# A triangular inverse in 64x64 tiles instead of 128x128, with the gates squashed earlier

## What was changed

Levels 0 to 4 work on the two 64x64 diagonal blocks of each head alone: X keeps them as 64 columns, and each product becomes two matmuls of 64x64 on the partitions 0 to 63 and 64 to 127. The turn back has 64-wide weights and ScalarE copies its result in two halves. The sixth level forms only the block off the diagonal. The first product of the next level is issued before the second product of the last chunk. ScalarE squashes both gates after levels 0 and 1 and loads the next table there, splits two weight blocks one level later, and takes the high part of the gated attention in level 4. GpSimd gates ahead of its two weight splits.

```diff
-            return ap.rearrange("p (o i) -> p o i", o=1).to_broadcast([P, 4, P])
+        def each(ap, n=P):
+            return ap.rearrange("p (o i) -> p o i", o=1).to_broadcast([P, 4, n])
+        HALF = (slice(0, 64), slice(64, 128))
+        def blocks(ap):
+            return ap[:, 0:256].rearrange("p (h i) -> p h i", h=4)
...
+            pool.wait_ge(S["gate_silu"], 1)
+            for p in range(4):
+                pool.tensor_tensor(qk_att[:, p, :], qk_att[:, p, :], gate[:, p, :], ALU.mult).then_inc(S["att_mix"], 1)
             lo(N_S1)
             lo(N_S1 + 1)
-            pool.wait_ge(S["gate_silu"], 2)
-            for p in range(4):
-                pool.tensor_tensor(qk_att[:, p, :], qk_att[:, p, :], gate[:, p, :], ALU.mult).then_inc(S["att_mix"], 1)
...
-                for h in range(DN_H):
-                    mm = pe.matmul(bank[c % 2][:, h * P:(h + 1) * P], AT[:, c, h, :], X[:, c, h, :], start=True, stop=True)
+                for h, g in product(range(DN_H), range(2)):
+                    o = slice(h * 64, h * 64 + 64)
+                    if l < N_LVL - 1:
+                        mm = pe.matmul(bank[c % 2][HALF[g], o], AT[HALF[g], c, h, HALF[g]], X[HALF[g], c, h, 0:64], start=True, stop=True)
+                    elif g == 0:
+                        mm = pe.matmul(bank[c % 2][HALF[1], o], AT[HALF[0], c, h, HALF[1]], X[HALF[0], c, h, 0:64], start=True, stop=True)
...
-                        mm = pe.matmul(bank[2 + c % 2][:, h * P:(h + 1) * P], XT[:, c, h, :], P1[:, c, h, :], start=True, stop=True)
+                        for r in HALF:
+                            mm = pe.matmul(bank[2 + c % 2][r, o], XT[r, c, h, r], P1[r, c, h, 0:64], start=True, stop=True)
...
-                        mm = pe.matmul(bank[4 + c % 2][:, h * P:(h + 1) * P], P1[:, c, h, :], XT[:, c, h, :], start=True, stop=True)
+                        mm = pe.matmul(bank[4 + c % 2][HALF[0], o], P1[HALF[1], c, h, 0:64], XT[HALF[1], c, h, HALF[1]], start=True, stop=True)
...
-                    mm = pe.transpose(bank[4 + c % 2][:, h * P:(h + 1) * P], X[:, c, h, :], ident)
+                    mm = pe.transpose(bank[4 + c % 2][HALF[0], h * P:(h + 1) * P], X[:, c, h, 0:64], ident)
...
             for l in range(N_LVL):
-                if l >= 1:
-                    prod1(l, 0)
                 for c in range(TT):
                     if c + 1 < TT:
                         prod1(l, c + 1)
+                    elif l + 1 < N_LVL:
+                        prod1(l + 1, 0)
                     prod2(l, c)
...
-                    act.activation(XT[:, c], four(bank[4 + c % 2][:, :]), ACT.Copy).then_inc(S["dn_xtc"], 1)
+                    for r in HALF:
+                        ins = act.activation(XT[r, c, :, r], four(bank[4 + c % 2][HALF[0], :])[:, :, r], ACT.Copy)
+                    ins.then_inc(S["dn_xtc"], 1)
                     if c % 2 == 1 and l < 4:
                         ada_loads(ADA_DN + 2 * l + c // 2 + 3)
-                if l in (1, 2):
-                    hi(N_S1 + l - 1)
+                    if l == 4:
+                        act.wait_ge(S["att_mix"], c + 1)
+                        act.activation(hh[:, 4 + c, :], qk_att[:, c, :], ACT.Copy).then_inc(S["att_hi"], 1)
+                if l == 0:
+                    evac(act, 32)
+                    act.activation(gate[:, :, :], gate[:, :, :], ACT.Silu).then_inc(S["gate_silu"], 1)
                 if l == 1:
                     act.activation(zs[:, :, :], zs[:, :, :], ACT.Silu).then_inc(S["gate_silu"], 1)
-                if l == 3:
-                    evac(act, 32)
-                    act.activation(gate[:, :, :], gate[:, :, :], ACT.Silu).then_inc(S["gate_silu"], 1)
...
+                    act.preload_act_table_set("natural_log_exp_and_others")
+                if l in (2, 3):
+                    hi(N_S1 + l - 2)
...
-                dve.tensor_copy(X[:, c], four(bank[4][:, :])).then_inc(S["dn_x"], 1)
+                for r in HALF:
+                    ins = dve.tensor_copy(X[r, c, :, 0:64], four(bank[4][r, :])[:, :, r])
+                ins.then_inc(S["dn_x"], 1)
...
-                dve.tensor_tensor(P1[:, c], four(bank[c % 2][:, :]), each(m(C_LVL + l)), ALU.mult).then_inc(S["dn_p1s"], 1)
+                if l < N_LVL - 1:
+                    ins = dve.tensor_tensor(P1[:, c, :, 0:64], blocks(bank[c % 2]), each(m(C_LVL + l)[:, 0:64], 64), ALU.mult)
+                else:
+                    ins = dve.tensor_copy(P1[HALF[1], c, :, 0:64], blocks(bank[c % 2][HALF[1], :]))
+                ins.then_inc(S["dn_p1s"], 1)
...
-                    dve.tensor_tensor(X[:, c], X[:, c], four(bank[2 + c % 2][:, :]), ALU.subtract).then_inc(S["dn_upd"], 1)
+                    dve.tensor_tensor(X[:, c, :, 0:64], X[:, c, :, 0:64], blocks(bank[2 + c % 2]), ALU.subtract).then_inc(S["dn_upd"], 1)
...
-                    dve.tensor_tensor(XT[:, c], XT[:, c], four(bank[4 + c % 2][:, :]), ALU.subtract).then_inc(S["dn_upd"], 1)
+                    off = XT[HALF[0], c, :, HALF[1]]
+                    dve.tensor_tensor(off, off, blocks(bank[4 + c % 2][HALF[0], :]), ALU.subtract).then_inc(S["dn_upd"], 1)
```

More of the change, by code:

```diff
@@ L77, in constants @@
     c[:, C_NMT0] = -1.0 * merge(1).T
-    for n in range(N_LVL):
-        c[:, C_LVL + n] = merge(2 << n)
+    for n in range(N_LVL - 1):
+        c[:, C_LVL + n, 0:64] = np.tile(merge(2 << n)[0:64, 0:64], (2, 1))
     d = i - (np.arange(SEQ)[None, :] - 3 * P)
@@ L286, in turned @@
             return ap.rearrange("p (h i) -> p h i", h=4)[:, :, ::-1]
-        def each(ap):
-            return ap.rearrange("p (o i) -> p o i", o=1).to_broadcast([P, 4, P])
+        def each(ap, n=P):
[3 more added lines that the diff above has]
+            return ap[:, 0:256].rearrange("p (h i) -> p h i", h=4)
         class Signals(dict):
@@ L2040, in update @@
                 if l < N_LVL - 1:
-                    dve.tensor_tensor(X[:, c], X[:, c], four(bank[2 + c % 2][:, :]), ALU.subtract).then_inc(S["dn_upd"], 1)
+                    dve.tensor_tensor(X[:, c, :, 0:64], X[:, c, :, 0:64], blocks(bank[2 + c % 2]), ALU.subtract).then_inc(S["dn_upd"], 1)
                 else:
-                    dve.tensor_tensor(XT[:, c], XT[:, c], four(bank[4 + c % 2][:, :]), ALU.subtract).then_inc(S["dn_upd"], 1)
+                    off = XT[HALF[0], c, :, HALF[1]]
+                    dve.tensor_tensor(off, off, blocks(bank[4 + c % 2][HALF[0], :]), ALU.subtract).then_inc(S["dn_upd"], 1)
+            masked(0, 0)
             for l in range(N_LVL):
-                masked(l, 0)
                 for c in range(TT):
@@ L2049, in _ @@
                         masked(l, c + 1)
+                    elif l + 1 < N_LVL:
+                        masked(l + 1, 0)
                     update(l, c)
@@ L2060, in _ @@
             dve.wait_ge(S["dn_u"], 4)
-            dve.wait_ge(S["gate_silu"], 1)
+            dve.wait_ge(S["gate_silu"], 2)
             for c in range(TT + 2):
```

## The computation

```python
CHUNK = 64
    tril_strict = np.tril(np.ones((CHUNK, CHUNK), dtype=bool), -1)
    ...
    a_mat = jnp.where(tril_strict, jnp.einsum('bhnid,bhnjd->bhnij', kb, kc) * decay, 0.0)
    l_mat = a_mat + jnp.eye(CHUNK, dtype=a_mat.dtype)
    u = lax.linalg.triangular_solve(l_mat, vc * bc[..., None], left_side=True, lower=True, unit_diagonal=True)
    w = lax.linalg.triangular_solve(l_mat, kb * jnp.exp(gc)[..., None], left_side=True, lower=True, unit_diagonal=True)
    ...
    y_dn = deltanet_branch(qkv_dn, z_dn, b_dn, a_dn, conv_w, a_log, dt_bias, dn_norm_w)
    y_att = dilated_attention_branch(qkv_att, gate_att, q_norm_w, k_norm_w, rel_bias)
    mixed = jnp.concatenate([y_dn, y_att], axis=-1).astype(x.dtype)
    return x + mixed @ w_out
```

## Baseline

| | |
|---|---|
| time, median of 3 | 1152.38 us (1150.73 to 1155.16) |
| profiled execution | 1154.81 us, span 1153.0 us |
| TensorE busy, weight loads busy | 1116.3 us (97%), 898.4 us (78%) |
| VectorE, ScalarE, GpSimd busy | 639.5, 467.3, 488.4 us |
| the chain that ended last | TensorE 91%, VectorE 4%, ScalarE 2% |
| granted TensorE clock, mean | 0.993 of full speed |

### Profiler output for the unedited kernel

One profiled execution on the slowest core, in us unless ns is written; L12 is line 12 of the kernel. 1 busy time (PEld: TensorE's weight loads), 2 busy tenths in 40 slices (PEclk: granted clock), 3 DMA queues, 4 the chain that ended last, 5 costly groups with the idle time before them and its releaser, 6 DMA issues.

```text
span 1153.0 us, 15332 instructions
## 1 busy us (share of the span) xinstructions
PE 1116.3 (97%) x5588; PEld 898.4 (78%) x5588; DVE 639.5 (55%) x1249; ACT 467.3 (41%) x786; POOL 488.4 (42%) x373
## 2 busy tenths in 40 slices
PE   7999999999999999999999989999999999999997
PEld 6777777777997777777777767878888888888886
DVE  4266888666764685777767856487433333310003
ACT  6354443465444345544425545435322322311124
POOL 5533323364251445233323315543655455454442
PEclk9999999989999999999999999999999999999999
DMA  8677565300330333444312212443333333322211
GB/s 178 148 174 149 131 137 136 103 28 1 119 101 1 96 114 105 138 147 147 128 38 73 74 37 82 147 128 83 109 93 89 109 83 99 109 87 95 109 38 73
DMA packets 114800, 116.33 MB, mean 101 GB/s; under 512 B 4817, under 2 KB 97191, under 8 KB 114740
## 3 DMA queue, kind: packets, MB, share of 16 engines
q1 hardware_dynamic: 99952, 88.68, 28.0%
q10 hardware_dynamic: 14212, 26.13, 7.0%
q0 software_dynamic: 576, 0.73, 0.2%
HBM read 113.41 MB, written 2.12 MB: 100 GB/s over the span
## 4 chain that ended last, share of the span: by engine, by line
PE 91%; DVE 4%; ACT 2%; DMA 1%; issue 1%; SPq 0%; POOL 0%; DVEq 0%; ACTq 0%; POOLq 0%
PE bank L684 25%; PE bank L686 24%; PE bank L685 24%; PE bank L874 2%; PE bank L900 2%; PE bank L881 2%; PE bank L1036 1%; PE bank L971 1%; DMA raw<-w_in 1%; PE bank L1051 1%; PE bank L822 1%; ACT whi L1299 1%; PE bank L721 0%; PE bank L929 0%; PE bank L940 0%
## 5 line engine op out<-in xcount | busy, mean ns | idle before, releaser
L480 POOL TENSOR_TENSOR wlo<-raw,whi 128x512 fp32r<-128x512 f32 x312 | 427.0, 1400 | 585.8 <-ACT whi L1299 585.8
L684 PE MATMUL bank<-h_hi,whi 128*128 128x512 f32 x952 | 383.1, 402 | 2.8 <-DVE att_gate L1959 1.4
L686 PE MATMUL bank<-h_hi,wlo 128*128 128x512 f32 x952 | 372.8, 392 | 0.0
L685 PE MATMUL bank<-h_lo,whi 128*128 128x512 f32 x952 | 372.8, 392 | 0.0
L684 PEld LDWEIGHTS bank<-h_hi,whi 128*128 128x128 f32 x952 | 180.4, 190 | 54.2 <-issue 14.8
L1299 ACT ACTIVATE whi<-raw 128x2048 fp32r<-128x2048 f32 (+1 forms) x79 | 150.3, 1902 | 167.8 <-PE bank L686 153.5
L686 PEld LDWEIGHTS bank<-h_hi,wlo 128*128 128x128 f32 x952 | 179.7, 189 | 38.7
L685 PEld LDWEIGHTS bank<-h_lo,whi 128*128 128x128 f32 x952 | 179.9, 189 | 35.9 <-issue 1.5
L1425 ACT ACTIVATE pT_a<-bank 128x256 f32<-128x256 f32 (+3 forms) x80 | 32.5, 406 | 185.0 <-PE bank L881 184.7
L1829 DVE SCALAR_TENSOR_TENSOR ada_acc<-ada_w,small,ada_acc 128x512 f32<-128x512 f32 x84 | 70.9, 844 | 1.3 <-DMA ada_w<-w_ada 1.0
L686 PE MATMUL bank<-ffn_hi,wlo 128*128 (+1 forms) x176 | 69.5, 395 | 0.0
(11 more groups left out here) (372 smaller groups left out, 1568.0 us busy)
## 6 DMA issues: line engine op xcount, KB each, us to landing
raw<-w_in SPq DMA_DIRECT2D x66, 512.0 KB, 5.8
ada_w<-w_ada ACTq DMA_DIRECT2D x96, 256.0 KB, 2.8
raw<-w_up SPq DMA_DIRECT2D x44, 512.0 KB, 4.6
raw<-w_down SPq DMA_DIRECT2D x22, 512.0 KB, 3.7
raw<-w_out SPq DMA_DIRECT2D x16, 512.0 KB, 4.5
x_tok<-x SPq DMA_DIRECT2D x4, 512.0 KB, 5.5
toe<-bias_rows SPq DMA_DIRECT2D x8, 256.0 KB, 13.3
raw<-w_branch_swa SPq DMA_DIRECT2D x4, 512.0 KB, 3.5
```

Source lines behind the costliest of these rows:

```text
L480: pool.tensor_tensor(wlo[s][:, c], raw[s][:, c], whi[s][:, c].bitcast(F32), ALU.subtract)\
L684: pe.matmul(ps, wh, h_hi, start=start, stop=False)
L685: pe.matmul(ps, wh, h_lo, start=False, stop=False)
L686: return pe.matmul(ps, wl, h_hi, start=False, stop=stop)
```

## Expected

TensorE bounds the inverse: 24 rounds of 2.23 us, about 53 us. Savings run from 3 us with quadrants in turn to 20 side by side, cut to about 15; likeliest 10 us, giving 1142 us, range 1129 to 1153.

## Timing with the edit

Change in run time: -1.1%.

The kernel takes 1140.26 us (median of 4, 1139.49 to 1142.22) against 1153.11 before: a ratio of 0.989 with a 95% interval of 0.987 to 0.9911, so it is faster by 12.8 us. The forecast was 1142, between 1129 and 1153.

A forecast was written before the change was run, and what follows sets the result against it.

The forecast's parts named there:

- The bound: Inverse: TensorE sets the round of 2.23 us; VectorE (0.69 us twice a round) and ScalarE (0.60 once) lie below.
- partly side by side, 10 us: Products of the inverse: likeliest case, the two quadrants' weight loads overlap in part, saving 10 us, so 1142 us.
- one after the other, nothing gained in the products: Products of the inverse: if quadrants load in turn, 16 passes take 0.88 us; 3 us saved in sum.
- The turns: Four turns back a round: with 64-wide weights they take 0.22 us instead of 0.45.
- full overlap: Products of the inverse: quadrants load side by side, 16 passes take 0.45 us, a round 1.4; 20 us saved, cut to about 15.
- The changes of tile shape: Rounds of the inverse: passing between tile shapes costs 0.14 us on each of two changes a round.
- The sixth level: Last level of the inverse: half the products, 3.6 us less in any case.
- ScalarE: Inverse: two half copies a round take about 0.8 us, an estimate from its 0.60.
- the squashes in the first two levels: ScalarE, first two levels: both squashes with table loads, with the half copies, cut the side-by-side saving from 20 to about 15 us.
- way to no gain: Inverse: quadrants in turn; shape changes and doubled ScalarE copies cost 0.5 us a round, 10 us, against 8 saved: 1154 us.

The follow-up runs named there:

- small tiles kept apart: Changed kernel with each product issued quadrant by quadrant, the second product taking the second quadrant first: 1150.89 us, ratio 0.9979.

## Looking back

### Why the prediction was right, and which steps failed

**The main cause, as forecast.** The change saved 12.8 us, mainly because two 64x64 quadrants of TensorE work side by side when consecutive passes alternate between them (a float32 matmul is two passes in the profile). With the same small tiles and the same order of all other work, but the passes of a product issued quadrant by quadrant, the kernel took 1150.89 us; alternating, on the same chip, 1139.90. That is 11.0 us from the order of the passes alone. A round (one level, one token tile: a first product, a second product, four transposes back) takes 2.23 us with 128x128 tiles, 2.20 with small tiles kept apart, 2.03 with four heads of one quadrant and then four of the other, and 1.64 alternating; the kernels took 1153, 1150.9, 1147.3 and 1140 us in that order.

The Trainium skill, in "TensorEngine Tiling (Array Packing)", section "Tiling Modes", says: "Different tiles can execute LdWeights and Matmul in parallel". The trace agrees: 16 alternating passes start within 0.46 us, as long as 8 passes of one quadrant take.

**What each part gave.** By the profiles the stage of the inverse lasted 56.1 us before, 53.4 with the new order of work on all engines alone, 50.4 with small tiles as well but kept apart, and 41.4 with alternating quadrants. So 9.0 of the 14.7 us saved there are the side-by-side work. It saves more in the rounds (20 x 0.56 = 11.2 us), but the faster kernel waits for other engines in places where the one kept apart does not. The medians of the second and third kernel are level (1150.7 and 1150.9 us); in the third the granted clock was 0.57 over 4 us behind the inverse, and in the second it was 1.00 there.

**The bound.** The prediction put the inverse on TensorE and VectorE and ScalarE below it. That held: a round shrank by 0.59 us, and 20 of them make 11.8. What was saved there stayed saved: the two profiles are 15.2 us apart at the last product behind the inverse and 15.3 at the end.

**How far side by side.** The likeliest case was "partly side by side, 10 us", with 16 passes between 0.45 and 0.88 us. They took 0.46 us, fully side by side; other terms took some of that back. That the forecast of 1142 us came within 2 us of the result is therefore partly luck: the overlap was better than its likeliest case and the turns were worse. Issued quadrant by quadrant, 16 passes start within 0.74 us, not 0.88, since some overlap is left where a product changes the quadrant, and a round keeps its old length. So the condition "one after the other, nothing gained in the products" came close.

**The turns: a step that failed.** The turns are the four transposes of X that end a round. The prediction read a cost of 0.055 us for weights 64 wide from twelve value passes of the attention, and so gave four turns 0.22 us instead of 0.45. They did not get cheaper: four turns 64 wide start 0.109 us apart, as 128 wide ones did before. The value passes alternate between the heads of a pair, whose outputs lie in different halves of the partitions, and the trace has them in pairs: 0.007 us between the two of a pair, 0.109 from pair to pair. The turns write one half only. So the row showed two halves side by side, not a cheap load. A turn also still streams 128 columns, and the trace prices these (start us, us, engine, line, operation, out<-in, shapes, count, kernel after):

```profile
276.05 1.02 PE L955 MATMUL bank<-dn_P,mats 128*128 128x512 f32 x2
276.91 1.05 PE L1005 MATMUL bank<-dn_qkv 128*128 128x128 f32 x8
```

Two float32 passes of 512 columns take 0.86 us to the next start, 0.43 each; in proportion that is 0.107 us for 128 columns (an estimate). So a turn could hardly have become cheaper by narrower weights, whatever these cost to load. Both readings are argued from the rows and the code: no run tried turns that alternate. The missing 20 x 0.23 = 4.6 us is the largest part of why full overlap gave 12.8 us and not 15 or more. For the products the same 0.055 us came out near the 0.058 of a 64x64 pass in one quadrant; as it was read from passes of another shape, two at a time, that too is luck.

**The changes of tile shape.** The prediction put 0.14 us on each of two a round, 0.28 together. At the pace of their passes two products (8 x 0.058 us each) and four turns (4 x 0.109) would take 1.37 us; the round takes 1.64. The 0.27 left over lie 0.05 in the first product, 0.12 in the second up to the first turn, and 0.09 behind the turns, so this term was right. With it, the turns (0.22) explain nearly all of why a round is 1.64 us and not the 1.40 of the prediction's full overlap. The Trainium skill, in "TensorEngine Tiling (Array Packing)", section "Tiling Modes", says that changing the tiling mode drains TensorE. The trace agrees in kind, with those 0.27 us a round.

**The sixth level: the other step that failed.** Half the products there were to save 3.6 us "in any case". The passes did shrink, but TensorE then stood idle for 0.82, 0.34 and 0.39 us, waiting for ScalarE's copies and VectorE: 1.55 us. In the kernel before it stood idle there for 0.59:

```profile
337.02 1.16 PE L1040 MATMUL bank<-dn_qkv,dn_P 128*128 128x128 f32 x8 [0.59 <-DVE dn_P L2036]
```

So about 1 us of the 3.6 went into waits. With so little work per tile the chain through the other engines sets the pace there.

**ScalarE.** Two half copies took 0.75 us a round against an estimate of 0.8. The prediction feared the squashes in the first two levels; in the changed kernel TensorE stood idle for only 0.47 and 0.61 us behind them. With small tiles and the old order of the engines a wait of 2.9 us appeared and the kernel took 1144.92 us, so the new order seems to belong to the gain, though by how much is open: the intervals overlap. With 128x128 tiles and the new order the kernel took 1150.72 us, not clearly different from before.

**No gain.** The prediction's way to no gain, quadrants in turn plus 0.5 us a round, did not occur: quadrants overlap, and ScalarE stayed below the round.

### What to carry to other kernels

When a product is block diagonal, cut it into quadrants and issue neighbouring passes to different ones: small tiles issued quadrant by quadrant gave 2.6 us with all else in the change, as much as the new order gave without them, and alternating gave another 11.0. Before a pace is read off a row as the cost of a narrow operand, look whether neighbouring passes go to different halves of the array, since then the row shows two at once, and whether the other operand is still as long. Once the main engine is this fast, long jobs of a side engine must be spread over the stage, as a single wait of 2.9 us undoes five rounds' gain.

### What the hardware showed that was not expected

Quadrants overlap across products too: with four heads of one quadrant issued and then four of the other, the second product's passes ran between the first's (starts 291.20, 291.26, 291.31 us), and a round took 2.03 us instead of 2.20. These passes start out of the program's order: three of the first product start after the second product's first one, though all 16 stand before it in the program.

The granted clock falls to about its lower level for some microseconds in two places, and not in every execution. The first is at the single-column passes of the norm and behind them, between 245 and 258 us, where TensorE is busy nearly all the time: of the changed kernel's two profiles one shows 0.87 and 0.71 over 245 to 253 us and the other 0.64 and 0.50, and the kernel before shows 0.65 and 0.50. The second is the end of the inverse. In the changed kernel the clock was 0.61 and 0.53 over 326 to 330 us in one profile, behind a window in which TensorE was busy 0.61 of 1 us; in the second it was 1.00 there, and the medians were 1140.26 and 1139.90. At this place three of six profiles with small tiles show the fall and neither of the two with 128x128 tiles, so whether the waits of small tiles bring it on stays open. An execution with full clock in both places took 1135.36 us.
